# Merge gates of the last twelve slabs as seven half products per 2x2 block

**Profiler page.** How to read it: one execution, slowest core, us unless ns; L and a number is a source line. 1 busy time by engine, 2 the same in 40 slices (tenths; PEclk the granted TensorE clock), 3 DMA queues, 4 the chain that set the end, 5 groups by cost and what they waited for, 6 DMA issues and landing times.

```text
span 2071.3 us, 29948 instructions; the slowest of 8 cores (2031.4 to 2071.3 us)
## 1 busy us (share of the span) xinstructions
PE 1977.2 (95%) x10938; PEld 1041.7 (50%) x10938; DVE 841.7 (41%) x1467; ACT 547.2 (26%) x1126; POOL 79.5 (4%) x152
## 2 busy tenths in 40 slices
PE   3999999999999999999999999999999999999996
PEld 2647565655655644444444444444444444444454
DVE  3824443544322313222123474434443454334456
ACT  3423232344543534011111222201220122012254
POOL 0000000000000000000000000000000000000000
PEclk9999999999999999999999999999999999999998
DMA  9631413132222223454556244445435544454434
GB/s 237 221 62 22 76 31 67 22 67 47 42 44 44 42 54 60 96 112 93 112 102 132 53 90 85 73 78 102 82 64 88 91 82 76 71 102 88 77 72 164
DMA packets 33863, 171.89 MB, mean 83 GB/s; under 512 B 3232, under 2 KB 10160, under 8 KB 19248
## 3 DMA queue, kind: packets, MB, share of 16 engines
q0 software_dynamic: 20912, 132.21, 36.3%
q1 hardware_dynamic: 12800, 37.67, 5.2%
HBM read 292.11 MB, written 9.96 MB: 146 GB/s over the span
## 4 chain that ended last, share of the span: by engine, by line
PE 89%; DVE 4%; issue 3%; ACT 2%; DMA 2%; DVEq 0%; ACTq 0%; SPq 0%
PE ps L716 28%; PE ps L995 24%; PE ps L939 20%; PE ps L741 8%; PE ps L924 5%; DMA arena<-xo 2%; PE ps L791 1%; PE ps L842 0%; PE ps L729 0%; DVE arena L1371 0%; DVE arena L1380 0%; PE ps L809 0%; DVE arena L1537 0%; DVE arena L1372 0%; DVE arena L1545 0%
## 5 line engine op out<-in xcount | busy, mean ns | idle before, releaser
L716 PE MATMUL ps<-arena 128*128 128x512 bf16 (+1 forms) x2880 | 656.9, 379 | 0.0
L995 PE MATMUL ps<-arena 128*128 128x512 bf16 x2352 | 510.1, 379 | 1.0 <-ACT arena L1287 0.5
L939 PE MATMUL ps<-arena 128*128 128x512 bf16 (+3 forms) x2096 | 417.4, 361 | 9.2 <-DVE arena L1682 7.2
L716 PEld LDWEIGHTS ps<-arena 128*128 128x128 bf16 (+1 forms) x2880 | 275.5, 98 | 297.2 <-issue 2.4
L995 PEld LDWEIGHTS ps<-arena 128*128 128x128 bf16 x2352 | 230.0, 98 | 278.9 <-issue 2.0
L939 PEld LDWEIGHTS ps<-arena 128*128 128x128 bf16 x2096 | 203.0, 98 | 223.2 <-issue 12.8
L741 PE MATMUL ps<-arena 128*128 128x256 bf16 x2048 | 251.3, 275 | 1.8 <-DVE arena L1344 1.8
L741 PEld LDWEIGHTS ps<-arena 128*128 128x128 bf16 x2048 | 198.3, 99 | 27.3 <-issue 2.2
L1287 ACT ACTIVATE arena<-ps 128x512 f32<-128x512 f32 x126 | 75.4, 598 | 492.3 <-PE ps L995 491.4
L1579 DVE TENSOR_TENSOR arena<-arena,ps 128x512 f32<-128x512 f32 (+3 forms) x176 | 111.8, 638 | 219.8 <-PE ps L939 219.8
L1571 DVE TENSOR_TENSOR arena<-ps,arena 128x512 f32<-128x512 f32 x64 | 44.3, 692 | 208.5 <-PE ps L924 203.4
(11 more groups left out here) (115 smaller groups left out, 1284.3 us busy)
## 6 DMA issues: line engine op xcount, KB each, us to landing
arena<-w_fgu POOLq DMA_DIRECT2D x44, 1024.0 KB, 8.2
arena<-w_rec POOLq DMA_DIRECT2D x28, 1024.0 KB, 9.2
arena<-w_fd POOLq DMA_DIRECT2D x32, 704.0 KB, 6.4
arena<-w_ma POOLq DMA_DIRECT2D x16, 1024.0 KB, 8.2
arena<-xo SPq DMA_DIRECT2D x8, 1024.0 KB, 13.0
arena<-xp SPq DMA_DIRECT2D x8, 1024.0 KB, 6.4
arena<-w_mu POOLq DMA_DIRECT2D x16, 512.0 KB, 8.2
arena<-xoT SPq DMA_DIRECT2D x16, 512.0 KB, 7.8
```

The costliest lines, as they stand in the source:

```text
L716: ins = pe.matmul(o, lhsT=wv[:, kt, c0:c0 + m], rhs=h[:, kt, :], start=kt == 0, stop=kt == KT - 1)
L939: ins = pe.matmul(o, lhsT=wv[:, kt, (nt % 2) * 128:(nt % 2) * 128 + 128], rhs=MT[:, kt, t0:t1], start=kt == 0, stop=kt == nk - 1)
L995: ins = pe.matmul(o, lhsT=lh[:, kt, :], rhs=rh[:, kt, c0:c1], start=fresh and kt == 0, stop=kt == 7, skip_group_check=not fresh)
```

**Starting point.**

| | before |
|---|---|
| median of 3 runs (lowest to highest) | 2075.25 us (2074.62 to 2135.01) |
| the profiled execution | 2072.98 us |
| its slowest core (3, an odd one): span | 2071.3 us |
| spans of odd cores | 2068.3 to 2071.3 us |
| spans of even cores | 2031.4 to 2033.3 us |
| granted TensorE clock | 0.991 to 0.994 |
| PE / VectorE / ScalarE busy on core 3 | 95% / 41% / 26% |
| chain that ended last: PE / VectorE / issue / ScalarE | 89% / 4% / 3% / 2% |
| four early slabs of the merge, core 3 | from 809.5 us |
| twelve late slabs, core 3 | 837.1 to 1085.9 us |
| output projection, core 3 | from 1087.9 us |

**Task.**

```python
gates = jax.nn.sigmoid(mg.astype(f32)).reshape(B, L, 2, D_MODEL)      # mg = h @ w_in[:, MG:]
m = gates[:, :, 0] * y_a.astype(f32) + gates[:, :, 1] * y_b.astype(f32)
return m.astype(h.dtype) @ w_out, sa, sb                              # y_a = o_a @ W_a_up, y_b = o_b @ W_b_up
```

**Change tried.** For slabs 4 to 15 the two gates of a slab are the rows, and the two halves of the owned tokens the columns, of a 2x2 block product with the input features split in two. It is made as seven products of 8 matmuls (P1 to P7) in place of eight, over 512 columns on odd cores and 264 (two quads for each slab) on even ones. P1, P6, P7 and P4 add up in one PSUM bank with copies by ScalarE between them, P5 and P3 in another. VectorE forms four weight sums for each slab (one of them in place in the ring) and, during the first four slabs, four half sums of the activations (one in place in HT). The four up products of a quad stand between the P's, the last of them behind the next quad's P1. The gate weights are laid out by gate instead of interleaved. Of the residual loads four (0, 1, 10, 11) go out when the first four slabs are merged, the other twelve when all are.

```diff
+def merge_order(R):
+    quads = [(nt, g) for nt in range(FILL, 16) for g in range(R.parts)]
+    out = []
+    for i, q in enumerate(quads):
+        out.append(("P1", q))
+        if i:
+            out.append(("ub1", quads[i - 1]))
+        out += [(p, q) for p in ("P6", "P2", "P7", "P5", "P4", "ua0", "P3", "ub0", "ua1")]
+    return out + [("ub1", quads[-1])]
...
-    for nt in range(16):
-        if nt >= FILL:
-            slab(("MA", nt), 1)
+    for nt in range(FILL):
         slab(("MU", nt), 1)
         for b in range(R.nb):
-            if nt >= FILL:
-                for q in ("ga", "gb"):
-                    group(("M", nt, b, q), eight, ("MA", nt))
             for q in ("ua", "ub"):
                 group(("M", nt, b, q), eight, ("MU", nt))
+    for nt in range(FILL, 16):
+        slab(("MA", nt), 1)
+        slab(("MU", nt), 1)
+    for p, q in merge_order(R):
+        key = ("W", p, q)
+        if p in ("P6", "P7", "P4"):
+            gt.again(key, ("W", "P1", q))
+        elif p == "P3":
+            gt.again(key, ("W", "P5", q))
+        else:
+            gt.add(key, eight)
+        if p in ("P1", "P5"):
+            gt.chained.add(gt.bank[key])
+        elif p in ("P4", "P3"):
+            gt.chained.discard(gt.bank[key])
+        if p == "P3":
+            st.last[("MA", q[0])] = gt.no[key]
+        elif p == "ub1":
+            st.last[("MU", q[0])] = gt.no[key]
...
+        MERGE = merge_order(R)
+        N_MQ = {q: i for i, q in enumerate([q for p, q in MERGE if p == "P1"])}
+        MT_FILL = FILL * NB
+        MT_ALL = MT_FILL + 2 * len(N_MQ)
+        MGA0, MGB0, MGA1, MGB1 = [[Fv(O_MG + (2 * x + i) * 4 * NQ, NQ) for i in range(2)] for x in range(4)]
...
+        HS = [Hv(O_X1 + (16 + 8 * i) * T_OWN, 4 * T_OWN).rearrange("p (k t) -> p k t", k=8) for i in range(3)]
...
             w.wait_ge(sbf_ready, len(N_SB))
-            for nt in range(16):
-                if nt >= FILL:
-                    ma = slab(("MA", nt), 4096).rearrange("p (k n) -> p k n", k=KT)
+            for nt in range(FILL):
                 for b, (t0, t1) in enumerate(FB):
-                    if nt >= FILL:
-                        features(("M", nt, b, "ga"), ma, 0, 128, HT[:, :, t0:t1])
-                        features(("M", nt, b, "gb"), ma, 128, 128, HT[:, :, t0:t1])
                     mu = slab(("MU", nt), 2048).rearrange("p (k n) -> p k n", k=8)
                     for q, c0, r0 in (("ua", 0, 0), ("ub", 128, 8)):
                         o = begin(("M", nt, b, q))[:, 0:t1 - t0]
                         for kt in range(8):
                             ins = pe.matmul(o, lhsT=mu[:, kt, c0:c0 + 128], rhs=OT[:, r0 + kt, t0:t1], start=kt == 0, stop=kt == 7)
                         ins.then_inc(gemm_done, 1)
+            def gate_product(p, q):
+                nt, g = q
+                key, i = ("W", p, q), N_MQ[q]
+                c0, c1 = g * NQ, (g + 1) * NQ
+                ring = slab(("MA", nt), 4096).rearrange("p (k n) -> p k n", k=32)
+                s1, s2, s4 = [x.rearrange("p (k n) -> p k n", k=8) for x in MSUMS[(nt - FILL) % 2]]
+                fresh = p in ("P1", "P2", "P5")
+                o = (begin(key) if fresh else ps[gt.bank[key]])[:, 0:NQ]
+                w_n = 4 * (nt - FILL)
+                if p == "P1":
+                    lh, rh = ring[:, 0:8, :], B11
+                elif p == "P2":
+                    lh, rh = ring[:, 8:16, :], B21
+                elif p == "P6":
+                    w.wait_ge(part_ready, 3 * i + 1)
+                    w.wait_ge(wsum_ready, w_n + 2)
+                    w.wait_ge(half_ready, 2)
+                    lh, rh = s2, HS[0]
+                elif p == "P5":
+                    w.wait_ge(wsum_ready, w_n + 1)
+                    w.wait_ge(half_ready, 4)
+                    lh, rh = s1, B12
+                elif p == "P7":
+                    w.wait_ge(part_ready, 3 * i + 2)
+                    w.wait_ge(wsum_ready, w_n + 3)
+                    lh, rh = ring[:, 16:24, :], HS[1]
+                elif p == "P4":
+                    w.wait_ge(part_ready, 3 * i + 3)
+                    w.wait_ge(half_ready, 3)
+                    lh, rh = ring[:, 24:32, :], HS[2]
+                else:
+                    w.wait_ge(full_ready, i + 1)
+                    w.wait_ge(wsum_ready, w_n + 4)
+                    lh, rh = s4, B22
+                for kt in range(8):
+                    ins = pe.matmul(o, lhsT=lh[:, kt, :], rhs=rh[:, kt, c0:c1], start=fresh and kt == 0, stop=kt == 7, skip_group_check=not fresh)
+                ins.then_inc(gemm_done, 1)
+            def up_product(p, q):
+                nt, g = q
+                mu = slab(("MU", nt), 2048).rearrange("p (k n) -> p k n", k=8)
+                c, r0 = (0, 0) if p[1] == "a" else (128, 8)
+                t0 = g * NQ + (HALF if p[2] == "1" else 0)
+                o = begin(("W", p, q))[:, 0:NQ]
+                for kt in range(8):
+                    ins = pe.matmul(o, lhsT=mu[:, kt, c:c + 128], rhs=OT[:, r0 + kt, t0:t0 + NQ], start=kt == 0, stop=kt == 7)
+                ins.then_inc(gemm_done, 1)
+            for p, q in MERGE:
+                if p[0] == "P":
+                    gate_product(p, q)
+                else:
+                    up_product(p, q)
             def columns(key, slab_key, nk, nt, b, upto=None):
...
                 n = t1 - t0
                 pe.matmul(begin(key)[:, 0:n], lhsT=ONES, rhs=ACC[b][:, 0:n], start=True, stop=True).then_inc(gemm_done, 1)
-            w.wait_ge(mt_ready, 16 * NB)
+            w.wait_ge(mt_ready, MT_ALL)
             acc_at = {}
             for x, (nt, b) in enumerate(column_order(R)):
                 acc_at[b] = x + 1
...
                     act.activation(out=GATE[nt][:, x, :], in_=GATE[nt][:, x, :], func=AF.Sigmoid).then_inc(gate_ready, 1)
-            z = 0
             w.wait_ge(state_out, 16 * 8 if PRE else 0)
-            for nt in range(FILL, 16):
-                for b, (t0, t1) in enumerate(FB):
-                    n = t1 - t0
-                    for x, q, u in ((0, "ga", "ua"), (1, "gb", "ub")):
-                        key = ("M", nt, b, q)
-                        o = gemm(key)[:, 0:n]
-                        if z >= 2:
-                            emptied_of(("M", FILL + (z - 2) // NB, (z - 2) % NB, u))
-                        else:
-                            w.wait_ge(sn_ready, g0[8]); w.wait_ge(x3_done, len(N_X3)); w.wait_ge(spread_done, v0[8]); w.wait_ge(os_done, g0[8]); w.wait_ge(on_ready, len(N_ON))
-                            for j in range(n_buf):
-                                w.wait_ge(sn_out[j], 16 * buf_of.count(j))
-                        act.activation(out=MGT[4 * (z % 2) + x][:, 0:n], in_=o, func=AF.Sigmoid).then_inc(emptied[gt.bank[key]], 1)
-                    z += 1
+            for p, q in MERGE:
+                key, i = ("W", p, q), N_MQ[q]
+                m = i % 2
+                if p == "P1":
+                    o = gemm(key)[:, 0:NQ]
+                    if i < 2:
+                        w.wait_ge(sn_ready, g0[8]); w.wait_ge(x3_done, len(N_X3)); w.wait_ge(spread_done, v0[8]); w.wait_ge(os_done, g0[8]); w.wait_ge(on_ready, len(N_ON))
+                        for j in range(n_buf):
+                            w.wait_ge(sn_out[j], 16 * buf_of.count(j))
+                    else:
+                        w.wait_ge(mt_ready, MT_FILL + 2 * (i - 2) + 1)
+                    act.activation(out=MGA0[m], in_=o, func=AF.Copy).then_inc(part_ready, 1)
+                elif p == "P6":
+                    o = gemm(key)[:, 0:NQ]
+                    w.wait_ge(mt_ready, MT_FILL + 2 * (i - 2) + 2 if i >= 2 else 0)
+                    act.activation(out=MGA1[m], in_=o, func=AF.Copy).then_inc(part_ready, 1)
+                elif p == "P7":
+                    act.activation(out=MGB1[m], in_=gemm(key)[:, 0:NQ], func=AF.Copy).then_inc(part_ready, 1)
+                    emptied_of(("W", "P2", q))
+                    act.activation(out=MGA0[m], in_=MGA0[m], func=AF.Sigmoid).then_inc(sig_ready, 1)
+                elif p == "P4":
+                    act.activation(out=MGB0[m], in_=gemm(key)[:, 0:NQ], func=AF.Sigmoid).then_inc(emptied[gt.bank[key]], 1)
+                    w.wait_ge(full_ready, i + 1)
+                    act.activation(out=MGB1[m], in_=MGB1[m], func=AF.Sigmoid).then_inc(sig_ready, 1)
+                elif p == "P3":
+                    emptied_of(key)
+                    act.activation(out=MGA1[m], in_=MGA1[m], func=AF.Sigmoid).then_inc(sig_ready, 1)
             sq = [0]
...
-            for nt in range(16):
+            def gate_weight_sums(nt):
+                i = nt - FILL
+                key = ("MA", nt)
+                w.wait_ge(ring_in[st.slot[key]], st.due[key])
+                ring = RING[st.slot[key]]
+                a11, a12, a21, a22 = [ring[:, x * 1024:(x + 1) * 1024] for x in range(4)]
+                s1, s2, s4 = MSUMS[i % 2]
+                if i >= 2:
```

(83 more changed lines are left out.)

**After the run.** New time over old: 0.9902, so faster.

| | before | after |
|---|---|---|
| median | 2075.25 us (3 runs) | 2054.92 us (2051.21 to 2056.16, 4 runs) |
| ratio of undisturbed runs, 95% interval | | 0.9902 [0.9885, 0.9919] |
| the profiled execution | 2072.98 us | 2054.74 us |
| its slowest core: span | core 3: 2071.3 us | core 1: 2053.2 us |
| spans of odd cores | 2068.3 to 2071.3 us | 2049.0 to 2053.2 us |

In some executions the cores of one die show a lower granted clock and take longer (of the kernel before 2135.01 us, and 2149.55 us in a fourth run that is not in the table); medians are given as they are, and the ratios with intervals leave such executions out.

A forecast was written before the change was run, and what follows sets the result against it. The prediction took PE's matmul count in the odd cores' merge as the bound: 20.8 us saved by 96 fewer matmuls, less 1.1 us for one new wait, gives -19.7 us, to 2055.6 us, range 2052 to 2062 us.

The forecast's parts named there:

- The price of a matmul: Gate products of twelve slabs on odd cores: 96 fewer matmuls of 512 columns at 0.217 us each save 20.8 us of PE.
- One new wait, 1.1 us: ScalarE copies between products into one bank: hidden by the 1.74 us product between, except P1 to P6 in the first quad.
- The way it named to a slower kernel: Copies between products into one bank: if the separating product hid nothing, 36 waits of 1.1 us cost 40 us, about 2094 us.
- VectorE's new work is hidden: Twelve merge slabs: four weight sums and nine operations, 9.0 us a slab, run beside 19.1 us of PE.
- 28.5 us of VectorE against 27.8 of PE: First four slabs: half sums, first weight sums and 24 operations slightly exceed PE's time; eight PSUM banks absorb that.
- Deferred residual loads cost nothing: Output projection: first deferred piece is wanted after a 3.5 us output group; free banks absorb late landings.
- The even cores don't decide: Even cores end 38 us earlier than odd ones, so they do not set the kernel's time.
- the chances: Whole kernel: faster by over 2% 0.02, within 2% 0.95, slower by over 2% 0.03.

**Why the time came out as forecast, and what the forecast missed.**

The forecast was 2055.6 us, 19.7 us under the time before, in a range of 2052 to 2062; the kernel took 2054.92 us. The main cause of the outcome is the number of matmuls of 512 columns that PE makes for the gates: 672 instead of 768 on each odd core, in a stage where PE idled only at its end, 2.0 us before and 1.9 after. Shown from both sides: the merge shrank from 278.4 to 259.0 us with the change, and with one product made twice, so that the count was 768 again with all the rest of the change kept, it took 279.7 us and the kernel 2074.63 us. That the median fell 0.7 us from the forecast is partly luck: core 1 came to the merge at 806.3 to 811.0 us in profiles of kernels that are the same up to there. The stage itself was forecast to shrink by 19.7 us and shrank by 19.4.

Point by point:

- **The price of a matmul.** It was taken as 0.217 us from the FFN's seven-product stage, 20.8 us for 96. Paying them back cost 20.7 us.
- **One new wait, 1.1 us.** The forecast held that a copy by ScalarE between two products into one bank (start 0.11 us after the last matmul, 0.60 us long, 0.37 us until PE goes on) is hidden by the product between, save in the first quad, where none stands between P1 and P6. PE idled 1.16 us there and nowhere else in the twelve slabs of core 1. With P6 put directly behind P1 in every quad PE had twelve such waits, 12.1 us, and the kernel took 2066.9 us. The term was a little small: a break costs 1.3 us in the first quad, since it also loses the 0.16 us by which matmuls in a row overlap. The way it named to a slower kernel, 36 waits not hidden, was measured for a third of them only: eleven more waits made the merge 12.7 us longer, a real price that this order of products avoids.
- **VectorE's new work is hidden: true for the odd cores, not quite for the even.** 9.0 us a slab were expected beside 19.1 us of PE; the trace has 108.0 us for twelve slabs, 9.0 each. In the early slabs VectorE worked almost without a break from 815.3 to 845.4 us, and PE didn't wait for it. With the fourth weight sum of each slab written five times, four more operations of 0.69 us, the merge of core 1 took 258.9 us against 259.0. The Trainium skill ("VectorE: DVE Perf Modes", section "What auto-detection actually checks") has tensor-with-tensor operations go twice as fast when every tensor is 16-bit with a step of one. The trace agrees: a weight sum over 1,024 bf16 elements and an operation over 512 float32 ones both take 0.69 us. For the early slabs the forecast put 28.5 us of VectorE against 27.8 of PE and held that the PSUM banks absorb it. On core 0 they did not wholly: PE waited for VectorE 0.8 us in the early slabs and 1.4 and 0.9 us in the first quad.
- **Deferred residual loads cost nothing.** The first add came 11 us after the projection began, and PE had banks to go on. In the kernel before, the same deferral alone gave 2074.04 us against 2074.09.
- **The even cores don't decide.** True, but for a thinner reason than was given. It was read from their lead of 38 us alone. Their merge (twelve slabs of core 0: from 259.0 to 248.8 us) gained half of what odd cores gained: 2,112 matmuls at 0.113 us, the price of the FFN's of the same width, replace 1,728 of 352 columns at 0.149 (257.22 / 1728), and PE idles 8.7 us where it idled 1.8. Of the 8.7 us, 4.9 are waits for a copy behind a weight sum that itself waited for the slab's gate weights to arrive (0 to 1.5 us on the other even cores), 2.3 are the first quad, and 1.4 the end. So their lead over the odd cores shrank from 38 to some 30 us. And their reserve is small: with the fourth weight sum of each slab written five times, core 0 lost 46 us in its twelve slabs and the even cores became the slowest (2061 to 2076 us), while core 1 lost nothing.
- **From the sum to the chances: the step that failed.** The sum was a gain of 19.7 us, and the whole range, 2052 to 2062 us, lay below the time before. The chances said something else: 0.95 on "within 2%", 0.02 on faster by over 2%. They follow from the bound of 2%, but nothing in them tells a gain of 1% from none, and read as the forecast they say that nothing changes. The runs showed a gain clear of noise in their place: the ratio is 0.9902 [0.9885, 0.9919], within 2% and wholly below 1. What was missing is the sentence that the kernel gets faster, by some 1%, with near certainty. No term of the sum failed by more than 0.3 us on the odd cores.

**What to carry to other kernels.**

Where PE never idles, a seven-product scheme is worth one eighth of the matmuls it covers, and it can be priced from the count alone, once each copy between two products into one bank has a product of other work in front of the next. Check that for the narrowest blocks any core has: sums over weights keep their length while the groups that must hide them shrink, and engines that work in order pass the delay on. The same holds for the loads that the sums wait for. Loads may be bunched behind a stage if enough PSUM banks stand free while the first adds wait.

**What the runs showed of the hardware.**

- Short gaps can cost more than their length. With the fourth weight sum written five times, PE of core 0 waited 12 times for a copy, at most 4.8 us each, and the mean granted clock of the stage fell from 1.00 to 0.95. Behind waits of 2.56, 2.78 and 4.77 us the same 40 matmuls took 6.06, 6.18 and 7.21 us, part of them at the lower of the two levels (1.2 and 2.4 GHz); behind waits of 2.54, 2.69 and 3.10 us they took 4.66 us as without a wait. Over all eleven waits with 40 matmuls behind them that is 12.0 us on top of the idle time.
- A break in a row of 512-column matmuls costs 0.16 us beyond the idle time: a matmul lasts 0.379 us in the records, and in a row the next starts after 0.216. With P6 put directly behind P1, eleven more breaks with 10.9 us of idle PE made the merge 12.7 us longer.
- Narrower matmuls pay a little for each one: in the FFN of core 0, 4,704 of 264 columns took 533.3 us, 0.1134 us each, or 0.429 ns a column; in that of core 1, 2,352 of 512 columns took 510.1 us, 0.217 us each, or 0.424 ns a column.
- With twelve of the sixteen loads of 512 KB issued within 10.1 us, the median of the sixteen from issue to landing was 12.5 us, against 7.8 before, and no wait of PE shows it.
